# Half of the expert loads of the middle pairs issued from ScalarE's queue

## The diff under test

Pairs 3 to 30 (`SCALAR_PAIRS`) are touched. Their units 1, 2 and 3 are skipped in SyncE's loop and issued by ScalarE through its own queue. ScalarE issues them right after the gate function of pair p, which itself follows `up_filled` of pair p: first unit 3 of pair p + 1, then units 1 and 2 of pair p + 2. SyncE goes on issuing units 0, 4 and 5 of those pairs, and all of the others, with the waits it had. Slots, counters, bytes and matmuls are as before.

```diff
+        SCALAR_UNITS, SCALAR_PAIRS = (1, 2, 3), range(3, PAIRS - 1)
+
         def moe_turn(p, k):
...
             for pair in range(PAIRS):
                 for k in (0, 3) if pair == 1 else (0, 1, 2, 4, 5, 3) if pair == 2 else range(0 if pair else 3, UNITS_PAIR):
+                    if pair in SCALAR_PAIRS and k in SCALAR_UNITS:
+                        continue
                     if (pair, k) == (1, 3):
...
             fullest = nc.scalar.value_load(cmax[0:1, 0:1], min_val=0, max_val=S)
+            def load_unit(p, k):
+
+                at = moe_slot(p, k)
+                act.dma_start(MOE_SLOTS[at], t["w1" if k == 1 else "w3"][2 * p + k % 2]).then_inc(moe_loaded[at], 16)
+
             for p in range(PAIRS):
                 act.wait_ge(up_filled, p + 1)
                 a_(silu, ps[0:64, UP, :], ACT.Silu).then_inc(silu_ready, 1)
+                if p + 1 in SCALAR_PAIRS:
+                    load_unit(p + 1, 3)
+                if p + 2 in SCALAR_PAIRS:
+                    load_unit(p + 2, 1)
+                    load_unit(p + 2, 2)
                 if p + 1 < PAIRS:
                     take_pair(p + 1)
```

## The program it belongs to

```python
def hier_moe(u, w_group, w_router, w1, w3, w2):
    ...
    def expert_block(args):
        xb, e = args
        return (jax.nn.silu(xb @ w1[e]) * (xb @ w3[e])) @ w2[e]

    ys = lax.map(expert_block, (xs, blk_expert)).reshape(P, D)
    ys = ys * row_w[:, None].astype(ys.dtype)
    out = jnp.zeros((T + 1, D), ys.dtype).at[row_tok].add(ys)[:T]
    return out.reshape(B, S, D)
```

## Where the time went without the edit

| what | before |
|---|---|
| median of 3 runs (lowest to highest) | 1544.85 us (1544.56 to 1547.64) |
| profiled execution: time, span | 1547.33 us, 1545.4 us |
| granted TensorE clock, mean over the span | 0.915 |
| TensorE matmul busy | 1249.1 us (81%) |
| VectorE / ScalarE busy | 549.4 us (36%) / 246.7 us (16%) |
| bytes moved | 501.57 MB, mean 325 GB/s |
| hardware queue q1 | 500.00 MB, 79.8% of 16 engines' span |
| chain that ended last | PE 57%, DMA 39% |

### One profiled run, no edit

How to read it: one execution, slowest core, us unless ns; L and a number is a source line. 1 busy time by engine, 2 the same in 40 slices (tenths; PEclk the granted TensorE clock), 3 DMA queues, 4 the chain that set the end, 5 groups by cost and what they waited for, 6 DMA issues and landing times.

```text
span 1545.4 us, 18885 instructions
## 1 busy us (share of the span) xinstructions
PE 1249.1 (81%) x8005; PEld 707.7 (46%) x8005; DVE 549.4 (36%) x1115; ACT 246.7 (16%) x710; POOL 17.8 (1%) x30
## 2 busy tenths in 40 slices
PE   8999999999999999986775775776675676577577
PEld 4665899944699544542232232232232233223223
DVE  6644478795846667521111111111111111111111
ACT  2425223211234101211010010010010001001001
POOL 2000000000000000100000000000000000000000
PEclk9999999999999999998898888888798788888889
DMA  9621656416433686999999999999999999999997
GB/s 305 226 101 55 222 172 217 143 50 218 150 123 109 223 304 238 379 427 427 427 429 428 428 428 429 428 428 429 428 429 429 428 428 428 428 428 428 430 425 326
DMA packets 94005, 501.57 MB, mean 325 GB/s; under 512 B 6861, under 2 KB 34881, under 8 KB 68736
## 3 DMA queue, kind: packets, MB, share of 16 engines
q1 hardware_dynamic: 93184, 500.00, 79.8%
q0 software_dynamic: 768, 0.85, 0.2%
HBM read 499.78 MB, written 1.05 MB: 324 GB/s over the span
## 4 chain that ended last, share of the span: by engine, by line
PE 57%; DMA 39%; DVE 1%; issue 1%; ACT 1%; SPq 1%; DVEq 0%
DMA arena<-in_w 38%; PE ps L1763 18%; PE ps L1336 8%; PE ps L1565 6%; PE ps L1560 4%; PE ps L1373 3%; PE ps L935 2%; PE ps L1146 2%; PE ps L940 2%; PE ps L985 2%; PE ps L1501 2%; PE ps L1661 1%; PE ps L1286 1%; DMA arena<-in_w_in 1%; PE ps L1439 1%
## 5 line engine op out<-in xcount | busy, mean ns | idle before, releaser
L1763 PE MATMUL ps<-arena,hT 128*32 128x512 f32 x1976 | 278.2, 724 | 253.9 <-DMA arena<-in_w 253.9
L1763 PEld LDWEIGHTS ps<-arena,hT 128*32 128x32 f32 x1976 | 69.7, 130 | 461.9 <-issue 321.6
L3018 DVE TENSOR_TENSOR moe_hid<-moe_hid,ps 64x512 f32<-64x512 f32 x32 | 22.1, 690 | 482.4 <-ACT moe_hid L3419 482.4
L1785 PE MATMUL ps<-arena,moe_turned 128*32 128x512 f32 x1024 | 116.7, 595 | 27.9 <-DVE moe_turned L3020 27.8
L1741 PEld LDWEIGHTS ps<-sel,h 128*128 128x128 f32 x992 | 113.2, 192 | 24.1 <-issue 24.1
L3419 ACT ACTIVATE moe_hid<-ps 64x512 f32<-64x512 f32 x32 | 18.8, 588 | 655.8 <-PE ps L1763 650.2
L1741 PE MATMUL ps<-sel,h 128*128 128x64 f32 x992 | 117.2, 276 | 0.0
L3403 ACT ACTIVATE hT<-ps,gcol 128x64 f32<-128x64 f32 x252 | 55.0, 328 | 156.8 <-PE ps L1741 156.8
L3020 DVE COPY moe_turned<-ps 128x512 f32<-128x512 f32 x32 | 22.1, 692 | 161.8 <-PE ps L1774 161.8
L1336 PE MATMUL ps<-arena 128*128 128x128 f32 x640 | 73.1, 275 | 0.0
L1785 PEld LDWEIGHTS ps<-arena,moe_turned 128*32 128x32 f32 x1024 | 32.5, 109 | 87.4 <-issue 69.8
(11 more groups left out here) (503 smaller groups left out, 1434.6 us busy)
## 6 DMA issues: line engine op xcount, KB each, us to landing
arena<-in_w SPq DMA_DIRECT2D x182, 2048.0 KB, 29.2
arena<-in_w_in SPq DMA_DIRECT2D x18, 2048.0 KB, 9.0
arena<-in_w_up SPq DMA_DIRECT2D x22, 1024.0 KB, 8.7
arena<-in_w SPq DMA_DIRECT2D x16, 1024.0 KB, 13.7
arena<-in_w_down SPq DMA_DIRECT2D x5, 2048.0 KB, 13.8
arena<-in_w_out SPq DMA_DIRECT2D x2, 2048.0 KB, 15.3
arena<-in_w_conv_out SPq DMA_DIRECT2D x2, 2048.0 KB, 7.7
arena<-in_w_attn_out SPq DMA_DIRECT2D x2, 2048.0 KB, 11.4
```

Of the source, the lines that this page charges most:

```text
L1763: last = mm(ps[k * CAP:(k + 1) * CAP, UP, :], x[:, c, (k % 2) * CAP:(k % 2 + 1) * CAP], w[:, at:at + DE], start=(c == 0), stop=(c == KC - 1))
L1785: last = mm(ps[k * CAP:(k + 1) * CAP, DN, :], a[:, m * 64 + (k % 2) * CAP:m * 64 + (k % 2 + 1) * CAP], w[:, at:at + 512], start=(m == 0), ...
```

## Timing with the edit

New time over old: 1.0064, so slower.

The kernel became slower: 1555.43 us median against 1545.25 us (four executions of each), a ratio of 1.0064 with a 95% interval of 1.0052 to 1.0076. That is 10.2 us more. The profiled execution took 1554.97 us, with a span of 1552.6 us.

A forecast was written before the change was run, and what follows sets the result against it. The prediction took transfers of expert weights to bound the kernel where the change acts. With 0 us saved and 0 us added unless the rate moved, it forecast 1544.5 us, range 1537 to 1552.

The forecast's parts named there:

- the middle pairs are bound by transfers at 428 GB/s and the change moves no byte: Both long stretches: DMA share 1.01 at 428 GB/s, TensorE busy about 130 of 200 us; no byte removed.
- ScalarE's issues are free: After the gate function: ScalarE gains about 1.4 us per pair, within 5.0 us idle; nothing on the path moves.
- 0 us saved, 0 us added, unless the rate itself moves: Sum over the whole kernel: no time change at an unchanged transfer rate; within 0.2% given chance 0.53.
- About as much outstanding: Both queues together: 1.1 units on ScalarE's, 2.3 on SyncE's, against some 3.2 before, so engines should not run dry.
- The named way to slower, two interleaved streams costing 1% of the rate, 1553 us,: In each of 28 pairs: 0.29 us lost, about 8 us in all; slower by over 0.2% had chance 0.23.
- An earlier unit 3 cannot shorten a saturated period: Transfer-bound pairs: unit 3 leads its own queue and arrives earlier, but this saves 0 us.

## Looking back

### Why the prediction was wrong

The main cause: two of the 84 moved transfers. Units 1 and 2 of pair 3 went out on ScalarE's queue at the moment when SyncE issued unit 3 of pair 2, the one that TensorE needed next. That unit then arrived 22.25 us after pair 1's up-matmuls instead of 12.86 us, and pair 2 began 9.4 us late. With only these two put back in SyncE's order and the other 82 left with ScalarE, the kernel took 1545.72 us instead of 1555.43.

- **That the middle pairs are bound by transfers at 428 GB/s and the change moves no byte** was right. The rate was 428 to 429 GB/s with two queues, a pair took 29.40 us against 29.41, and the engines did not run dry.
- **That ScalarE's issues are free** was right: 1.32 us for three, inside 5.01 us of idle time.
- **The step that failed is "0 us saved, 0 us added, unless the rate itself moves".** It took the end of the transfers for the end of the kernel. The end is the last wait of TensorE for weights plus the work behind it, some 47 us from pair 30's up-matmuls on. Before, most of that ran under the last transfers. After, 2.3 units fewer were still to come when pair 30 began; counted from pair 0's up-matmuls in the profiled executions, the transfers of weights ended after 891 us instead of 890, and the kernel after 911.4 us instead of 901.0. A saturated stream that carries the wrong bytes first loses time that no rate shows.
- **"About as much outstanding" on the two queues** was the estimate that hid this. It counted 1.1 units on ScalarE's queue and 2.3 on SyncE's. In a middle pair ScalarE's first unit landed 19.9 us after its issue, 2.0 units at 9.8 us a unit, so 1.0 stood ahead of it, about as estimated; SyncE's landed after 23.1 us, so 1.4 stood ahead, not 2.3. Above all it was a count of units in flight, not of units that had landed before they were due. And it took a steady pair; what counted was the hand-over, at pairs 1 to 3, where TensorE had idled only 2.37 and 1.44 us per pair before the change and so had no room to catch up.
- **The named way to slower, two interleaved streams costing 1% of the rate, 1553 us,** came near the time for a wrong reason. With two queues in every pair but only unit 3 on ScalarE's, the kernel took 1544.91 us against 1545.03 (ratio 0.9993 to 1.0012). And with one queue, in which units 4 and 5 were issued ahead of unit 3, it took 1556.09 us (ratio 1.0063), the same loss without any second queue.
- **"An earlier unit 3 cannot shorten a saturated period"** was right, but a lag of TensorE behind the stream can shift all the periods that follow. How much of it stays depends on where it comes in. With the split begun at pair 8, where TensorE waits for transfers anyway, the lag rose to 9.8 us and fell to 3.7 us one pair later, and the time was 1548.65 us. With the split ended after pair 26 the lag of 13.6 us was gone by pair 28, and the time was 1549.03 us. The last few microseconds of these two are not settled. In the second, a slower last down-matmul group (5.34 us, 4.00 before) and about 2 us of transfer time missing at the hand-over back are part of them.

The range of 1537 to 1552 us was built on a change of rate and so ended 3.4 us short.

How the two queues share is plain in the trace: a unit lands every 9.8 us on ScalarE's queue, where one queue alone moved a unit in 4.9 us. The Trainium skill, in "DMA: Bandwidth & Descriptors", section "Issuing engines are not separate DMA queues", says that transfers started by different engines run on the same 16 DMA engines and interleave, and that issuing from several saves only the time of issuing; the section "Queues, rings and completion order" adds that an engine takes turns between the queues that have work. The trace agrees, with 9.8 against 4.9 us, and shows what follows: a load on the second queue does not wait for the loads ahead of it in the first. ScalarE's first two units landed 15.9 and 25.3 us after their issue, and the unit due next, issued on SyncE's queue at the same moment, came after 22.25 us.

### What to carry to other kernels

When loads saturate the transfer engines, one queue in order of need brings each unit at its earliest; moving loads that are due later to a second queue gives them a share of the bandwidth now, half of it here, and the unit that is due next pays. Look for it not in the rate but in how many bytes are still to come when the last dependent work starts, and in the waits at the first pairs, where the compute engine has no idle time to catch up. If a second queue is wanted, put the unit that is due soonest on it first. With that unit alone on it the kernel took 1544.91 us, and with all three and that one first from the start 1545.72 us, so it cost about 1 us at most and gained nothing. Handing over later, where the compute engine waits for transfers anyway, gave back only part of the lag (1548.65 us).

### What the runs showed of the hardware

While both had work, two queues shared the engines evenly, without any loss of total rate: 428 to 429 GB/s over the middle 400 us, with units of 2048 KB landing every 9.8 us on ScalarE's queue. A unit issued on ScalarE's empty queue took longer than 9.8 us: 15.9 us in the kernel after, and 13.8 us with the split begun at pair 8. So it got its half only some 4 to 6 us after its issue, by estimate from these numbers.

A late transfer cost TensorE more than its wait. In the kernel before, pair 2's up-matmuls came after 2.37 us of idle time and took 7.07 us; in the kernel after they came after 11.76 us and took 8.67 us, in a stretch (690 to 700 us) whose granted clock was 0.83 of full speed, a mixture of the levels 1.2 and 2.4 GHz, against 1.00 before. The last down-matmul group was slower too in some executions. It took 5.34 us with the split ended after pair 26, where the slice from 1535 to 1540 us had a granted clock of 0.66. It took 5.26 us with one queue and units 4 and 5 ahead of unit 3, where no wait for a transfer stood on the chain after 1504 us and the granted clock was 0.69. In the kernel after it took 3.64 us, at 1.00; the 4.00 us in the kernel before, also at 1.00, include a wait for its last transfer. So a late transfer is not the only thing that goes before a lower clock; what lowered it at the end is not shown.
